# Two-layer hybrid decoder step: query projections moved into the input projection, its last eight tiles into the attention slots

### What is the reference?

```python
def one_mixing_block(l, x, pos):                      # cut from reference.py
    h = rmsnorm(x, norm_mix[l])
    proj = h @ w_in[l]                                # 1024 -> 14 tiles of 128 (RWKV) + q, kv, rope (MLA)
    p_rwkv, shift_last = token_shift(proj[..., :RWKV_PROJ], shift0[l], shift_mu[l])
    o_rwkv, wkv_last = rwkv7_mix(p_rwkv, wkv0[l], ...)
    q_lat, q_rope, c_kv, k_rope = mla_project(proj[..., RWKV_PROJ:], pos, mla_q_norm[l], mla_w_uq[l],
                                              mla_kv_norm[l], mla_w_uk[l])
    o_lat = attend(l, q_lat, q_rope, c_kv, k_rope)    # prompt: causal; sample: 2048 past rows in 16 pages + new row
    o_mla = jnp.einsum('bthc,chd->bthd', o_lat, mla_w_uv[l]).reshape(B, T, MLA_WIDTH)
    return x + jnp.concatenate([o_rwkv, o_mla], axis=-1) @ w_out[l]

def token_shift(p, prev, mu):
    p_prev = jnp.concatenate([prev[:, None, :], p[:, :-1]], axis=1)
    return p + (p_prev - p) * mu, p[:, -1]
# rwkv7_mix: a = sigmoid(a0 + ad @ a_up); kk = k * k_k / max(norm, 1e-12); k = k * (1 + (a - 1) * k_a); b = kk * a
#   S = S * w - (S kk) b + v k;  o = S r   (decay w from cumulative sums; the kernel works in chunks of 64)
```

### What was edited?

The query projections (from `cq`), the latent queries and the gates now stand between tiles 5 and 9 of the input projection. Tiles 10 to 17 stand in attention slots 0 to 3, two in each; the key norms follow in slot 0. As `ring_c` and `hT` stay in use until tile 17, seven of the eight rows have their pages in three other homes, and only row 6 uses `ring_c` with `hT`; the waits before each row's page loads follow from that. The vectors' turn and the second gate product move behind the last slot's transposes, some operands of the chunk work are made earlier or change engines' order, and several arena regions trade places. The products computed and the bytes loaded are the same.

```diff
-C_RING_A = 4
+C_RING_A = 5
 SP_PAGES = 16
-RECORDS = 4
+RECORD_OF = (0, 1, 2, 0, 1, 2, 3, 1)
 NEAR = 12
 GATE_BANKS = (1, 7, 1, 7)
 UV_BANKS = (3, 5, 6, 7)
+TILE_BANKS = (0, 1, 2, 3, 0, 1, 2, 3, 4, 5, 6, 7, 6, 7, 6, 7, 6, 7)
+SLOT_TILES = {0: (10, 11), 1: (12, 13), 2: (14, 15), 3: (16, 17)}
 MIXED = [12, 13, 4, 5, 6, 7, 0, 1, 2, 3, 8, 9, 10, 11]
...
                 for n in range(C_BLOCKS):
                     if n == C_RING_A:
                         near_pages(2)
+                    if n == C_OUT - 1:
+                        sp.wait_ge(*signal("pv_ready").at(1))
+                        near_pages(3)
                     if n == C_OUT:
-                        for b in range(3, NS):
-                            sp.wait_ge(*(signal("pv_ready").at(b - 3) if b > 3 else signal("proj_ready").at(18)))
-                            near_pages(b)
-                        sp.wait_ge(*signal("pv_ready").at(NS))
+                        sp.wait_ge(*signal("pv_ready").at(2))
+                        near_pages(4)
+                        sp.wait_ge(*signal("pv_ready").at(3))
+                        near_pages(5)
+                        sp.wait_ge(*signal("proj_ready").at(18))
+                        near_pages(6)
+                        sp.wait_ge(*signal("pv_ready").at(5))
+                        near_pages(7)
+                        sp.wait_ge(*signal("pv_ready").at(7))
                         sp.sem_inc(signal("record_free").sem, 1)
...
-                wait_apart(pool, signal("shifted").at(RW))
-                stored.by(pool.dma_start(t["o_shift"][layer], shift_out))
                 for b in range(2, NS):
-                    wait_apart(pool, signal("pv_ready").at(b - 3) if b > 3 else
-                               signal("qlat_ready").at(H) if b == 2 else signal("proj_ready").at(18))
+                    if b == NS - 1:
+                        wait_apart(pool, signal("shifted").at(RW))
+                        stored.by(pool.dma_start(t["o_shift"][layer], shift_out))
+                    wait_apart(pool, signal("qlat_ready").at(H) if b == 2 else
+                               signal("proj_ready").at(18) if b == 6 else
+                               signal("pv_ready").at({3: 1, 4: 2, 5: 3, 7: 5}[b]))
...
+            def dense(n):
+
+                if 4 <= n < 8:
+                    pe.wait_ge(*signal("proj_out").at(n - 3))
+                elif n in (8, 9):
+                    pe.wait_ge(*signal("qr_ready").at(n - 7))
+                elif n in (10, 11):
+                    pe.wait_ge(*signal("wa_out").at(n - 3))
+                elif n >= 12:
+                    pe.wait_ge(*signal("proj_out").at(n - 1))
+                project(C_IN, n, TILE_BANKS[n], hT, "proj_ready")
 
...
-                for n in range(2, 18):
-                    if n >= 4:
-                        pe.wait_ge(*signal("proj_out").at(n - 3))
-                    project(C_IN, n, n % 4, hT, "proj_ready")
-                    if n == 5:
-                        pe.wait_ge(*signal("mla_sq_ready").at(2))
-                        for k in range(QT):
-                            last = mm(bank[4][:, 0:NT], ones[:], sq[:, k, :], k == 0, k == QT - 1)
-                        signal("mla_sum_ready").by(last)
-                        signal("mla_sum_ready").by(mm(bank[5][:, 0:NT], ones[:], sq[:, QT, :]))
-                        pe.wait_ge(*signal("proj_out").at(4))
-                        signal("rot_ready").by(mm(bank[6][:, 0:NT], c("rot"), kr_raw))
-                    if 9 <= n < 13:
-                        gate(2 * n - 18)
-                        gate(2 * n - 17)
-                    if n in (13, 15):
-                        key_norm(n - 13)
-                        key_norm(n - 12)
-
-                pe.wait_ge(*signal("cq_ready").at(1))
-                pe.wait_ge(*signal("proj_out").at(18))
                 un = sw("uq_nope", a=QT, j=NJ, n=P)
                 ur = sw("uq_rope", a=QT, j=2, n=P)
+                uk = sw("uk", j=NJ, n=CL)
+
+                def latent_queries(first):
+                    for h in range(first, first + 4):
+                        o0 = NOPE * (h % 2)
+                        if first == 0:
+                            pe.wait_ge(*signal("proj_out").at(h + 5))
+                        else:
+                            pe.wait_ge(*signal("qlat_out").at(h - 3))
+                        signal("qlat_ready").by(mm(bank[h % 4][:, 0:NT], uk[o0:o0 + NOPE, h // 2, :],
+                                                   qn[o0:o0 + NOPE, h // 2, :]))
+
+                dense(2)
+                dense(3)
+                pe.wait_ge(*signal("mla_sq_ready").at(2))
+                for k in range(QT):
+                    last = mm(bank[4][:, 0:NT], ones[:], sq[:, k, :], k == 0, k == QT - 1)
+                signal("mla_sum_ready").by(last)
+                signal("mla_sum_ready").by(mm(bank[5][:, 0:NT], ones[:], sq[:, QT, :]))
+                dense(4)
+                pe.wait_ge(*signal("proj_out").at(4))
+                signal("rot_ready").by(mm(bank[6][:, 0:NT], c("rot"), kr_raw))
+                dense(5)
+                pe.wait_ge(*signal("small_loaded").at(2))
+                pe.wait_ge(*signal("cq_ready").at(1))
                 for j in range(NJ):
+                    if j == 2:
+                        pe.wait_ge(*signal("kr_ready").at(1))
                     for k in range(QT):
-                        last = mm(bank[j][:, 0:NT], un[:, k, j, :], cq[:, k, :], k == 0, k == QT - 1)
+                        last = mm(bank[4 + j][:, 0:NT], un[:, k, j, :], cq[:, k, :], k == 0, k == QT - 1)
                     signal("q_ready").by(last)
-                pe.wait_ge(*signal("ckv_ready").at(1))
+                dense(6)
                 for g in range(2):
+                    pe.wait_ge(*signal("q_out").at(g + 1))
                     for k in range(QT):
                         last = mm(bank[4 + g][:, 0:NT], ur[:, k, g, :], cq[:, k, :], k == 0, k == QT - 1)
                     signal("q_ready").by(last)
-                pe.wait_ge(*signal("kk_norm_out").at(4))
-                for T in range(2):
-                    last = tp(bank[6][:, T * P:T * P + P], ckv[:, T * P:T * P + P])
-                signal("ckv_turned").by(last)
+                pe.wait_ge(*signal("q_out").at(NJ))
+                gate(0)
+                gate(1)
+                dense(7)
+                gate(2)
+                gate(3)
                 for g in range(2):
                     pe.wait_ge(*signal("q_out").at(NJ + g + 1))
                     signal("rot_ready").by(mm(bank[4 + g][:, 0:NT], c("rot"), qr_raw[:, g, :]))
-                uk = sw("uk", j=NJ, n=CL)
-                for h in range(H):
-                    o0 = NOPE * (h % 2)
-                    pe.wait_ge(*signal("q_out").at(min(NJ, h // 2 + 1) if h < 4 else NJ))
-                    if h >= 4:
-                        pe.wait_ge(*signal("qlat_out").at(h - 3))
-                    signal("qlat_ready").by(mm(bank[h % 4][:, 0:NT], uk[o0:o0 + NOPE, h // 2, :],
-                                               qn[o0:o0 + NOPE, h // 2, :]))
+                gate(4)
+                gate(5)
+                latent_queries(0)
+                gate(6)
+                gate(7)
+                dense(8)
+                latent_queries(4)
+                dense(9)
+                pe.wait_ge(*signal("qlat_out").at(H))
                 pe.wait_ge(*signal("qr_ready").at(2))
                 sel = c("sel", 4)
-                spread = bank[7][:, 0:H * NS].rearrange("p (a g b) -> p a g b", a=2, g=4)
+                spread = bank[3][:, 0:H * NS].rearrange("p (a g b) -> p a g b", a=2, g=4)
                 for g in range(4):
                     last = mm(spread[:, :, g, :], sel[:, g, :], qr[:, :, SEQ:NT])
                 signal("qs_ready").by(last)
+                pe.wait_ge(*signal("ckv_ready").at(1))
+                pe.wait_ge(*signal("proj_out").at(9))
+                for T in range(2):
+                    last = tp(bank[4][:, T * P:T * P + P], ckv[:, T * P:T * P + P])
+                signal("ckv_turned").by(last)
                 attention()
...
                 units = len(UNITS)
-                pe.wait_ge(*signal("qlat_out").at(H))
                 scores(0)
                 prompt_scores(0)
                 for b in range(NS):
                     if b == NS - 1:
+                        wait_apart(pe, signal("proj_out").at(18))
                         fresh()
-                        turn_vectors()
-                        pe.wait_ge(*signal("gate_out").at(1))
-                        gate_rows(2)
                     if 0 < b <= units:
                         prompt_turn(b - 1)
                     if b == units:
                         pe.wait_ge(*signal("score_out").at(units))
                         pe.wait_ge(*signal("gd_ready").at(1))
+                        pe.wait_ge(*signal("proj_out").at(18))
                         gate_rows(0)
```

(181 more changed lines are left out.)

104 lines of the change are left out of this document (37 added, 67 removed).

### What did one profiled run look like?

The page is one execution under the profiler, slowest core; times in us unless marked ns, Lnnn a source line. Parts: engine busy times, 40 slices in busy tenths (PEclk is TensorE's granted clock), DMA queues, the critical chain, the costliest instruction groups (busy, mean ns, idle before and its releaser), DMA issues.

```text
span 1682.5 us, 39854 instructions
## 1 busy us (share of the span) xinstructions
PE 1640.0 (97%) x15034; PEld 1492.8 (89%) x15034; DVE 1154.6 (69%) x2219; ACT 374.0 (22%) x974; POOL 110.5 (7%) x156
## 2 busy tenths in 40 slices
PE   7999999989999999999999999999899999999997
PEld 6999998668887889999999999877698878899997
DVE  7887746878581338887788877568777530688877
ACT  3221013552101312220022210135420033122200
POOL 0000000224000000000000000003320000000000
PEclk9999999999999999999999999999999999999999
DMA  7543843661267454452544547437404683444343
GB/s 268 195 159 149 273 164 115 206 222 35 107 235 273 168 200 138 163 218 95 213 172 168 193 145 257 147 118 237 179 4 182 234 294 123 175 175 168 151 147 111
DMA packets 70151, 293.40 MB, mean 174 GB/s; under 512 B 8577, under 2 KB 35394, under 8 KB 41714
## 3 DMA queue, kind: packets, MB, share of 16 engines
q1 hardware_dynamic: 60386, 235.33, 39.5%
q0 software_dynamic: 9616, 56.16, 9.2%
HBM read 282.86 MB, written 8.59 MB: 173 GB/s over the span
## 4 chain that ended last, share of the span: by engine, by line
PE 87%; DVE 5%; SPq 3%; issue 2%; ACT 1%; DMA 0%; DVEq 0%; ACTq 0%
PE bank L682 48%; PE bank L423 35%; DVE arena L1795 3%; SPq L503 3%; PE bank L1088 2%; PE bank L426 1%; PE bank L864 1%; ACT arena L1490 1%; DVE sq L1795 0%; SPq L499 0%; DVE rstd L1839 0%; DMA ring_c<-in_pages 0%; DVE sq L1813 0%; PE bank L1076 0%; DVE hT L1795 0%
## 5 line engine op out<-in xcount | busy, mean ns | idle before, releaser
L682 PE MATMUL bank<-arena 128*128 128x132 f32 x3104 | 392.8, 277 | 0.0
L682 PEld LDWEIGHTS bank<-arena 128*128 128x128 f32 x3104 | 370.0, 190 | 0.8 <-ACT sq L1514 0.7
L1795 DVE TENSOR_TENSOR arena<-arena 128x512 f32<-128x512 f32 (+6 forms) x467 | 247.5, 530 | 58.1 <-ACT arena L1519 40.2
L1514 ACT ACTIVATE sq<-bank 128x132 f32<-128x132 f32 (+1 forms) x352 | 107.0, 307 | 442.7 <-PE bank L682 440.5
L423 PE MATMUL bank<-arena 64*64 64x64 f32 (+5 forms) x3568 | 184.6, 268 | 5.0 <-DVE arena L1795 3.3
L682 PE MATMUL bank<-hT,arena 128*128 128x132 f32 x1344 | 179.2, 277 | 2.7 <-ACT sq L1514 2.6
L423 PEld LDWEIGHTS bank<-arena 64*64 64x64 f32 (+3 forms) x3568 | 145.6, 135 | 38.1 <-issue 26.9
L423 PE MATMUL bank<-arena,ring_c 128*128 128x264 f32 (+1 forms) x768 | 174.0, 386 | 1.4 <-ACT arena L1490 1.4
L423 PEld LDWEIGHTS bank<-arena,ring_c 128*128 128x128 f32 x768 | 145.3, 190 | 28.3 <-issue 5.1
L682 PEld LDWEIGHTS bank<-hT,arena 128*128 128x128 f32 x1344 | 164.3, 190 | 3.3 <-issue 1.7
L682 PE MATMUL bank<-arena,ring_b 128*128 128x132 f32 x1408 | 166.9, 277 | 0.0
(11 more groups left out here) (174 smaller groups left out, 1636.6 us busy)
## 6 DMA issues: line engine op xcount, KB each, us to landing
ring_c<-in_blocks SPq DMA_DIRECT2D x56, 1024.0 KB, 5.0
ring_a<-in_ffn_gu SPq DMA_DIRECT2D x46, 1024.0 KB, 4.8
arena<-in_ffn_gu SPq DMA_DIRECT2D x40, 1024.0 KB, 4.8
ring_b<-in_ffn_down SPq DMA_DIRECT2D x32, 1024.0 KB, 4.9
arena<-in_pages SPq DMA_DIRECT2D x112, 144.0 KB, 3.4
ring_b<-in_ffn_down SPq DMA_DIRECT2D x16, 768.0 KB, 4.7
arena<-in_mem_k POOLq DMA_DIRECT2D x8, 1024.0 KB, 8.0
arena<-in_mem_v POOLq DMA_DIRECT2D x8, 1024.0 KB, 6.7
```

The lines of the kernel that those rows point to most:

```text
L682: last = nc.tensor.matmul(out, tile_of(weights, k), rhs, start=start and k == 0, stop=stop and k == len(operands) - 1, skip_group_check=True)
L1514: signal(f"copied{k}").by(nc.scalar.activation(out, in_, ACT.Copy), times)
L1795: chain(nc.vector.tensor_tensor(out, a, b, op), out_of(done))
```

### How long did it take before?

| | us |
|---|---|
| median of 3 runs (lowest, highest) | 1684.42 (1678.38, 1684.99) |
| profiled execution: own time, span | 1684.08, 1682.5 |
| PE busy, share of the span | 1640.0, 97% |
| DVE busy | 1154.6, 69% |
| ACT busy | 374.0, 22% |
| chain that ended last | PE 87%, DVE 5%, SPq 3%, issue 2% |
| granted TensorE clock, mean | 0.991 |

### What did the forecast say?

TensorE was taken to bound the stage, so only its pauses count: -4 + 4.5 us per layer, about zero in all, taken as -1 us. Forecast 1683 us, range 1671 to 1695.

### Faster or slower?

New time over old: 1.0040, so close to no change.

| | before | after |
|---|---|---|
| median of 11 runs (lowest, highest), us | 1684.99 (1678.38, 1686.31) | 1691.43 (1686.76, 1694.55) |
| ratio, 95% interval | | 1.0040 [1.0029, 1.0051] |
| profiled execution: own time, span | 1684.08, 1682.5 | 1686.76, 1685.2 |
| PE busy, us | 1640.0 | 1634.8 |

The changed kernel is slower by 0.4%, 6.4 us. Its profiled execution is its fastest one, so the trace shows 2.7 us of that. The 11 runs lie between a mean granted clock of 0.992 (1686.76 us) and 0.985 (1694.55 us).

The account below looks back on a forecast made before the run.

Parts of the forecast that it names:

- moved products save nothing of themselves: Input projection and attention slots: moving eight tiles into the first four slots moves 29 us per layer, saves none.
- the pages make a wait: End of the attention slots: TensorE stalls about 4.5 us for row 6's and 7's pages, against 0.5 to 1.2 us before.
- The sum: Per layer, pauses that go against pauses that come: -4 + 4.5 us, or about zero in all.
- two rows in one queue: After slot 3: row 7's pages issue behind row 6's, about 18 us against some 13.5 us of TensorE work.
- the sentence on the slower side: Strongest slower way: the two page stalls also lower the granted clock and the gate pause stays; time 1696 us.
- The gate rows' 0.6 and 1.8 us: Attention tail: both pauses go, as the vectors' turn and second gate product stand behind other work.
- The queries' 0.5 us: Before the queries: a TensorE pause of about 0.5 us per layer goes.
- The entry of the chunk work: There perhaps 1 us per layer goes, as operands are made earlier and the clock dips less.
- The 1 us that the sum gave the key norms: Between slots 0 and 1: exchange with VectorE and ScalarE's square root, with table changes, may add 1 us.

### Why was the prediction wrong?

The prediction was 1683 us, 1 us faster, with a range to 1695 us; the kernel takes 1691.4 us, 6.4 us slower than before. The range held the time, the direction was wrong.

**Main cause.** The change keeps two buffers in use until tile 17, at the end of the fourth attention slot, and they are the home of row 6's pages; row 7's home comes free one slot later. TensorE then waits for pages 5.4 us in layer 0 and 4.5 us in layer 1, against 0.5 and 0.8 us before. Three runs show that the late pages are what makes it slower. With the loads of rows 6 and 7 left out the changed kernel took 1681.05 us instead of 1692.03 us. With tile 17 projected ahead of its slot's values, so that row 6's pages went out some 3 us earlier, it took 1686.00 us and could not be told from the kernel before (ratio 1.0011 [0.9995, 1.0028]). And the kernel before, with nothing but those two rows loaded as late as in the changed kernel, took 12.4 us more (ratio 1.0074 [1.0051, 1.0098]).

**Right: moved products save nothing of themselves, and the pages make a wait.** The sum reckoned with two rows in one queue: 18 us from the end of slot 3 to row 7's landing, against 13.5 us of work until TensorE scores row 7, and so with 4.5 us of wait. Measured are 4.2 to 5.5 us, in two traces of two layers each. That the size fits is partly luck, for the wait stands one row earlier: all of it came at row 6, which TensorE needed after only 7.5 us of work, and whose pages took 12.6 us from the first step to the last landing, where the prediction had read 10.5 us for one row. Its last page alone took 5.45 us to land beside row 7's first ones, and row 7's pages landed without a wait of their own. The Trainium skill, in "DMA: Bandwidth & Descriptors", section "Queues, rings and completion order", says that each DMA engine takes turns between the queue rows that have work. The trace agrees as far as it goes: with loads for row 7 issued by GpSimd and SyncE before row 6's had landed, the DMA share was 1.03 and the last page took 5.45 us, against 2.74 us in the kernel before; with row 6's pages issued some 3 us earlier, ahead of row 7's, none of SyncE's twelve took over 3.9 us.

**The failed step: the price of that wait.** The sum took the wait at its length, 4.5 us less the old page pauses, so 3.3 to 4 us net per layer, 7 to 8 us in all. What a pause does to the granted clock stood in no term of it, only in the sentence on the slower side. Late pages alone, put into the kernel before, cost 12.4 us. Taken out of the changed kernel they gave 11.0 us, and 14.6 us if the unexplained 3.6 us at that run's end are set apart. The whole program's times are too coarse to tell this from the length of the waits (the interval of the 12.4 us is 8.6 to 16.5), but the traces show it in the stretch that the change touches, from the first projected tile of a layer to the first late centring products of its RWKV output. The changed kernel takes 194.3 and 193.6 us for it; without page loads for rows 6 and 7 it takes 186.2 and 187.4 us. That is 8.1 and 6.2 us for waits of 5.4 and 4.5 us. Of it some 5.1 and 1.7 us are lower clock, by an estimate from the granted clock in windows of 2.5 us, and 3.9 and 4.7 us are idle time of TensorE. The clearest case is the kernel without row 6's pages alone: a wait for row 7's pages and one for VectorE took the place of most of the old wait, so that TensorE's idle time fell by only 1.0 and 0.3 us, but the clock stayed at its full level, and the stretch was 5.3 and 4.6 us shorter.

**Where the lower clock stands.** Behind the page wait it is seen every time: in layer 0 of the changed kernel the granted clock was 0.83 in the ten microseconds after it, without page loads for rows 6 and 7 it was 1.00. The changed kernel has a second low stretch, 0.83 from 370 to 390 us, and that one can't be put on the page wait. With the old order of the tail put back it is gone although the page wait was 4.8 us, without page loads layer 1 has one all the same (0.83 from 1200 to 1210 us), and so has the kernel before (0.83 from 380 to 390 us). The Trainium skill, "TensorE: Matmul & The Clock Gate", Part 1 (the HAM clock gate), has the clock set by how busy TensorE has been of late. The traces agree behind the page waits; at 445 to 455 us of the kernel before, the clock was 0.65 with no pause of TensorE in the 20 us ahead, and no run here shows why.

**What offset it.** The sum took 4 us per layer for the gate rows, the queries and the entry of the chunk work. In pauses much less went: apart from the page waits TensorE is idle for 5.8 and 5.9 us of that stretch, against 6.9 and 7.1 us before. The gate rows' 0.6 and 1.8 us did go, but 1.2 us for VectorE's copy of the statistics came in the same tail. The queries' 0.5 us became two of 0.5 us and one of 0.3 us. The entry of the chunk work has 2.6 us of pauses in layer 0, where it had 2.0 us, and 2.7 us in layer 1, where it had 2.9 us. Putting the old order of the tail back brought pauses of 2.4 and 1.9 us back and left the time at 1691.05 us, against 1692.03 us. In time the term was nearly right once the pages were out of the way: with no page waits the stretch is 5.0 and 3.6 us shorter than in the kernel before (191.2 and 191.0 us), and less the old page pauses that is 4.5 and 2.8 us; part of it, in layer 0, is clock that was not lost. The median then shows 2.7 us in all. The 1 us that the sum gave the key norms did not come: no pause stands in slot 0 or 1.

**The last 2 us.** The terms added up to +0.5 us per layer, +1 us in all, and the forecast went to -1 us because the old pauses were seen in a trace and the new ones only inferred. It was the inferred wait that came in full, and the seen pauses that were mostly replaced by others.

**What stays open.** With row 6 alone not loaded the kernel took 1688.26 us although the same stretch is 2 us shorter in each layer than in the kernel before. Some 4 us are the longer end of the program. The rest lies at least in part in stretches of lower clock outside the changed code, which differ from trace to trace; its profiled execution (1685.8 us) lies below its median. Why the clock is low in one trace and not in another with the same instructions is not known. How much of its cost in the changed kernel follows from the page wait, and how much from VectorE's pauses at the entry of the chunk work, was not tried apart.

### What carries over to other kernels?

When work is moved, follow the buffers that it keeps in use, and ask for each who loads into it next, how long that load takes from its first issue to its last landing, and how much work the bottleneck engine has until then; here 12.6 us from the free home to the last landing stood against 7.5 us of work. Price the pause above its length: in this case about 5 us of it cost 5.5 to 6.2 us a layer by the program's times, and 6.2 to 8.1 us by the traces, with the lower clock behind it. And loads in one queue hide each other, so taking the longest wait away may only show the next; reckon with them together.

### What did the runs show of the hardware?

- Page loads on SyncE go out one in 0.57 us (12 in 6.56 us, after 0.74 us for reading their numbers), and with GpSimd's four the pages of a row fill the DMA engines meanwhile (share 0.91 to 1.02 from 336 to 342 us where row 6's loads ran by themselves, 1.03 and 332 GB/s where row 7's came on top). So a faster issue alone would probably meet full engines, and the row needs its home earlier; only the second was tried.
- Behind each of the eight page waits of 4.2 to 5.5 us, in four kernels or repeats of two layers each, the granted clock fell to 0.50, its lower level, within about 2 us of the wait's end and was back at 1.00 after 3 to 7 us. Behind the four waits of 2.7 to 2.9 us it did so once (0.50 at 1184 to 1186 us, with tile 17 early).
- In the stage of 640 us between the stretches that the change touches, layer 0's and layer 1's, the traces of the kernels differ by up to 5 us with the same instructions; by the estimate from the granted clock, 0 to 6.8 us are lost there. A stretch at 440 to 460 us at 0.83 of the clock is in the trace before and not in that after: from the end of the first such stretch to the cross attention they took 187.0 and 183.6 us. The same products in the kernel before and in the changed one:

```profile
602.26 28.74 PE L423 MATMUL bank<-arena,ring_c 128*128 128x264 f32 x128 [0.68 <-ACT arena L1490]
```

```profile
601.95 28.74 PE L425 MATMUL bank<-arena,ring_c 128*128 128x264 f32 x128 [0.68 <-ACT arena L1544]
```

The changed kernel ends layer 0's stretch 3 us later and is level again at 602 us. One trace of each would have said that the change costs 2.7 us; the medians of 11 runs say 6.4 us.
